# Weights of a decoder trunk stored in DRAM in the order of their loads

### Which function is being tuned?

```python
cond = jax.nn.silu(c)
for i in range(DEPTH):
    mod = (cond @ ada_w[i] + ada_b[i])[:, None, :]              # ada_w: 2 x 2048 x 12288
    sh1, sc1, g1, sh2, sc2, g2 = jnp.split(mod, 6, axis=-1)
    h = rmsnorm(x, norm_mix[i]) * (1.0 + sc1) + sh1
    if i % 2 == 0:
        y = nsa_mla_mixer(h, ...)    # w_in 2048 x 3672, compression 2 x (4096 x 256), w_uq, w_ukv, w_out 2048 x 2048
    else:
        y = fox_mixer(h, ...)        # w_in 2048 x 8208, w_out 2048 x 2048
    x = x + g1 * y
    h = rmsnorm(x, norm_ffn[i]) * (1.0 + sc2) + sh2
    x = x + g2 * swiglu(h, ffn_w1[i], ffn_w3[i], ffn_w2[i])     # 2048 x 5632, 2048 x 5632, 5632 x 2048
return rmsnorm(x, final_norm)
```

### What was edited?

The host stores each weight matrix as a sequence of units: for each unit a block of 128 rows (one for each partition) of 2048 consecutive f32. The two narrow pieces (88 gate and key columns, 16 forget columns) become one block each; the first of them was loaded by two transfers with a semaphore of its own. The units of the two opening vectors are stored in the same way, in addition to `ada_w`, which stays as it was for the row units. Which unit is loaded when, into which buffer and behind which wait is the same.

```diff
+def tiled(w, starts, n, per=4):
+
+    a = w.reshape(-1, per, P, w.shape[-1])
+    return np.ascontiguousarray(np.stack([a[..., s:s + n].transpose(0, 2, 1, 3).reshape(-1, P, per * n) for s in starts]))
...
-        def rows(w, cols, n, per=4, tiles=KT):
-
-            return [(w[k * P:(k + per) * P, cols:cols + n].rearrange("(k p) n -> p k n", p=P), per, n, k)
-                    for k in range(0, tiles, per)]
+        def rows(w, n, per=4):
+
+            return [(w[k], per, n, per * k) for k in range(w.shape[0])]
...
                 if u.kind == "r":
-                    at = D * seg + u.kt0
-                    src = t["ada_w"][layer][P * kt:P * kt + 512, at:at + 512].rearrange("(k p) n -> p k n", p=P)
-                    sp.dma_start(m.RAW[:, slot, :].rearrange("p (k n) -> p k n", n=512), src).then_inc(full, 16)
+                    sp.dma_start(m.RAW[:, slot, :], t["ada_open"][seg, u.kt0 // 512, kt // 4]).then_inc(full, 16)
                     return
                 sp.dma_start(m.RAW[:, slot, :], t["ada_w"][layer][P * kt:P * kt + P, D * seg:D * seg + D]).then_inc(full, 16)
                 return
-            dst = m.w_view(m.RAW, u).rearrange("p (k n) -> p k n", n=u.cols)
-            if isinstance(u.src, tuple):
-                sp.dma_start(dst[:, :, 0:24], u.src[0]).then_inc(full, 16)
-                m[f"kr_full{slot}"].tick(sp.dma_start(dst[:, :, 24:88], u.src[1]), u.kt0, 16)
-            else:
-                sp.dma_start(dst, u.src).then_inc(full, 16)
+            sp.dma_start(m.w_view(m.RAW, u), u.src).then_inc(full, 16)
...
-                        at = slice(512 * up.first, 512 * up.first + 512) if first else bass.ds(i * 512 + 512 * up.first, 512)
+                        at = slice(P * up.first, P * up.first + P) if first else bass.ds(i * P + P * up.first, P)
                         of = m.first_turn[n] if first and up.peel else n
-                        src = (w1 if of < 4 else w3)[512 * (of % 4):512 * (of % 4) + 512, at]
-                        sp.dma_start(m.RAW[:, slot, :].rearrange("p (k n) -> p k n", n=512),
-                                     src.rearrange("(k p) n -> p k n", p=P)).then_inc(m.raw_full[slot], 16)
+                        sp.dma_start(m.RAW[:, slot, :], (w1 if of < 4 else w3)[of % 4][at, :]).then_inc(m.raw_full[slot], 16)
...
-            src = t["ada_w"][0][512 * i:512 * i + 512, D * SH1 + 512 * g:D * SH1 + 512 * g + 512].rearrange("(k p) n -> p k n", p=P)
-            sp.dma_start(m.PRO[:, n % RING, :].rearrange("p (k n) -> p k n", n=512), src).then_inc(m.pro_full[n % RING], 16)
+            sp.dma_start(m.PRO[:, n % RING, :], t["ada_open"][SH1, g, i]).then_inc(m.pro_full[n % RING], 16)
```

More of the change, by code:

```diff
@@ L93, in spread_positions, with laid_out, up @@
     return s
+def tiled(w, starts, n, per=4):
+    a = w.reshape(-1, per, P, w.shape[-1])
+    return np.ascontiguousarray(np.stack([a[..., s:s + n].transpose(0, 2, 1, 3).reshape(-1, P, per * n) for s in starts]))
+def laid_out(a):
+    even, fox = a["even_w_in"][0], a["fox_w_in"][0]
+    gates = np.concatenate([even[:, 2560:2584], even[:, 3608:3672]], axis=1)
+    wide, quads = range(0, D, 512), range(0, FF, 512)
+    def up(w):
+        return np.stack([tiled(w[layer], quads, 512).transpose(1, 0, 2, 3).reshape(4, -1, 2048) for layer in range(2)])
+    return {
+        "even_in": tiled(even, [512 * i + 24 * (i > 4) for i in range(7)], 512), "even_gates": tiled(gates, [0], 88, KT)[0, 0],
+        "even_out": tiled(a["even_w_out"][0], wide, 512),
+        "cmp_in": np.stack([tiled(a["nsa_cmp_w1_" + n][0], [0], 256, 8)[0] for n in "kv"]),
+        "mla_q": tiled(a["mla_w_uq"][0], range(0, 1536, 384), 384), "mla_kv": tiled(a["mla_w_ukv"][0], range(0, 2048, 512), 512),
+        "fox_in": tiled(fox, [*range(0, 3 * D, 512), *range(3 * D + 16, 4 * D + 16, 512)], 512), "fox_f": tiled(fox, [3 * D], 16, KT)[0, 0],
+        "fox_out": tiled(a["fox_w_out"][0], wide, 512),
+        "ffn_1": up(a["ffn_w1"]), "ffn_3": up(a["ffn_w3"]), "ffn_2": np.stack([tiled(a["ffn_w2"][layer], wide, 512) for layer in range(2)]),
+        "ada_open": np.stack([tiled(a["ada_w"][0], range(D * seg, D * seg + D, 512), 512) for seg in (SH1, SC1)])}
 class Unit:
@@ L354, in make_plan @@
         plan = self.plan = Plan()
-        def rows(w, cols, n, per=4, tiles=KT):
-            return [(w[k * P:(k + per) * P, cols:cols + n].rearrange("(k p) n -> p k n", p=P), per, n, k)
-                    for k in range(0, tiles, per)]
-        win, wout, fin, fout = (t[n][0] for n in ("even_w_in", "even_w_out", "fox_w_in", "fox_w_out"))
+        def rows(w, n, per=4):
+            return [(w[k], per, n, per * k) for k in range(w.shape[0])]
         self.prologue, self.scales = [], []
@@ L370, in weight_unit @@
         def weight_unit(c, g):
-            src, nk, cols, kt0 = rows(win, 512 * c, 512)[g]
+            src, nk, cols, kt0 = rows(t["even_in"][c], 512)[g]
             opening[c].append(plan.unit("w", src=src, nk=nk, cols=cols, kt0=kt0))
@@ L383, in make_plan @@
         weight_unit(2, 3)
[L384 to L388, removed]
+        self.even_in = [plan.chunk("even_in", i, rows(t["even_in"][i], 512), buf=i, early=opening[i]) for i in range(3)]
+        self.even_in += [plan.chunk("even_in", i, rows(t["even_in"][i], 512), 4, buf=(i + 1) % 2) for i in range(3, 7)]
+        self.even_in.append(plan.chunk("even_in", 7, [(t["even_gates"], KT, 88, 0)], buf=0))
         self.cmp_in, self.nsa_ada = [[], []], []
-        for i, n in enumerate(("nsa_cmp_w1_k", "nsa_cmp_w1_v")):
-            for src, nk, cols, kt0 in rows(t[n][0], 0, 256, per=8, tiles=32):
+        for i in range(2):
+            for src, nk, cols, kt0 in rows(t["cmp_in"][i], 256, per=8):
                 self.cmp_in[i].append(plan.unit("r", src=src, nk=nk, cols=cols, kt0=kt0))
                 self.nsa_ada.append(plan.unit("a"))
-        self.mla_in = ([plan.chunk("mla", i, rows(t["mla_w_uq"][0], 384 * i, 384, tiles=4), 1, buf=(i + 1) % 2) for i in range(4)]
-                       + [plan.chunk("mla", 4 + i, rows(t["mla_w_ukv"][0], 512 * i, 512, tiles=4), (2, 2, 1, 1)[i], buf=(i + 1) % 2) for i in range(4)])
+        self.mla_in = ([plan.chunk("mla", i, rows(t["mla_q"][i], 384), 1, buf=(i + 1) % 2) for i in range(4)]
+                       + [plan.chunk("mla", 4 + i, rows(t["mla_kv"][i], 512), (2, 2, 1, 1)[i], buf=(i + 1) % 2) for i in range(4)])
         early, self.out_ada, self.out_order = [[], []], [], []
         for n, count in enumerate((0, 1, 1, 1, 2, 1, 1, 2)):
-            src, nk, cols, kt0 = rows(wout, 512 * (n % 2), 512)[n // 2]
+            src, nk, cols, kt0 = rows(t["even_out"][n % 2], 512)[n // 2]
             early[n % 2].append(plan.unit("w", src=src, nk=nk, cols=cols, kt0=kt0))
@@ L401, in make_plan @@
             self.out_order += [early[n % 2][-1]] + self.out_ada[-1]
-        self.even_out = [plan.chunk("out0", i, rows(wout, 512 * i, 512), (0, 0, 5, 0)[i], early=early[i] if i < 2 else ()) for i in range(4)]
+        self.even_out = [plan.chunk("out0", i, rows(t["even_out"][i], 512), (0, 0, 5, 0)[i], early=early[i] if i < 2 else ()) for i in range(4)]
         def ffn(layer, ada_up, ada_down):
@@ L409, in ffn @@
                 for i in range(4):
-                    ws = [(t["ffn_w2"][layer][512 * (first + c):512 * (first + c + 1), 512 * i:512 * i + 512]
-                           .rearrange("(k p) n -> p k n", p=P), 4, 512, 4 * ((c + 1) % n)) for c in range(n)]
+                    ws = [(t["ffn_2"][layer, i, first + c], 4, 512, 4 * ((c + 1) % n)) for c in range(n)]
                     down.append(plan.chunk(f"down{layer}{k}", i, ws, ada_down[k][i]))
@@ L425, in make_plan @@
             for s in range(2):
-                src, nk, cols, kt0 = rows(fin, D * s, 512)[g]
+                src, nk, cols, kt0 = rows(t["fox_in"][4 * s], 512)[g]
                 first[s].append(plan.unit("w", src=src, nk=nk, cols=cols, kt0=kt0))
@@ L429, in make_plan @@
         for s, (kind, part) in enumerate(self.fox_kind):
-            weights = rows(fin, 3 * D, 16, per=KT) if kind == "f" else rows(fin, D * "qkv".index(kind) + 512 * part, 512)
+            weights = [(t["fox_f"], KT, 16, 0)] if kind == "f" else rows(t["fox_in"][4 * "qkv".index(kind) + part], 512)
             self.fox_in.append(plan.chunk("fox", s, weights, 1, buf=2 if kind == "f" else s % 2 if s < 2 else (s + 1) % 2, early=first[s] if s < 2 else ()))
         self.fox_first = sorted(self.fox_in[0].w + self.fox_in[1].w, key=lambda u: u.s)
-        self.fox_g = [plan.chunk("fox_g", i, rows(fin, 3 * D + 16 + 512 * i, 512), (3, 2, 3, 2)[i], buf=i % 2) for i in range(4)]
-        self.fox_out = [plan.chunk("out1", i, rows(fout, 512 * i, 512), (3, 3, 3, 0)[i], buf=i % 2) for i in range(4)]
+        self.fox_g = [plan.chunk("fox_g", i, rows(t["fox_in"][12 + i], 512), (3, 2, 3, 2)[i], buf=i % 2) for i in range(4)]
+        self.fox_out = [plan.chunk("out1", i, rows(t["fox_out"][i], 512), (3, 3, 3, 0)[i], buf=i % 2) for i in range(4)]
```

(8 more changed lines are left out.)

### What does the profiler show before the change?

The page is one execution under the profiler, slowest core; times in us unless marked ns, Lnnn a source line. Parts: engine busy times, 40 slices in busy tenths (PEclk is TensorE's granted clock), DMA queues, the critical chain, the costliest instruction groups (busy, mean ns, idle before and its releaser), DMA issues.

```text
span 2516.7 us, 29148 instructions
## 1 busy us (share of the span) xinstructions
PE 2422.9 (96%) x11664; PEld 1986.2 (79%) x11664; DVE 1701.0 (68%) x1352; ACT 1030.2 (41%) x981; POOL 13.8 (1%) x29
## 2 busy tenths in 40 slices
PE   5899799999999999999999999999999999999998
PEld 3677688778878887888877888888788888888886
DVE  6878977876776667666766666777867554445446
ACT  2234435543333333333544444545433333333334
POOL 0000000000000000000000000000000000000000
PEclk8899989999999999999999999999999999999999
DMA  9979966867886878778878897998678656556553
GB/s 358 354 277 344 328 248 243 308 235 260 314 321 235 295 260 317 248 282 296 228 164 227 194 222 196 271 313 304 237 254 313 233 185 197 186 185 199 184 190 127
DMA packets 266837, 637.68 MB, mean 253 GB/s; under 512 B 16352, under 2 KB 27360, under 8 KB 245360
## 3 DMA queue, kind: packets, MB, share of 16 engines
q1 hardware_dynamic: 264800, 627.35, 75.4%
q0 software_dynamic: 1360, 6.33, 0.7%
q10 hardware_dynamic: 576, 2.59, 0.3%
HBM read 634.10 MB, written 2.13 MB: 253 GB/s over the span
## 4 chain that ended last, share of the span: by engine, by line
PE 82%; DVE 8%; DMA 4%; issue 3%; ACT 2%; SPq 0%; DVEq 0%; ACTq 0%
PE PS L1167 25%; PE PS L1169 24%; PE PS L1168 24%; DVE WLO L1915 2%; ACT WHI L685 1%; DVE ACC L1928 1%; DMA RAW<-in_fox_w_in 1%; DMA PRO<-in_ada_w 1%; DMA RAW<-in_ada_w 1%; DVE ACC L2034 1%; PE PS L1245 1%; PE PS L1752 1%; PE PS L1336 1%; PE PS L1337 1%; DVE WLO L2517 1%
## 5 line engine op out<-in xcount | busy, mean ns | idle before, releaser
L1167 PE MATMUL PS<-WHI,AHI 128*128 128x512 f32 x2024 | 796.0, 393 | 9.7 <-DVE WLO L1915 8.0
L1169 PE MATMUL PS<-WHI,ALO 128*128 128x512 f32 x2024 | 788.9, 390 | 0.0
L1168 PE MATMUL PS<-WLO,AHI 128*128 128x512 f32 x2024 | 788.3, 389 | 0.0
L1915 DVE TENSOR_TENSOR WLO<-RAW,WHI 128x2048 fp32r<-128x2048 f32 (+2 forms) x217 | 492.1, 2268 | 327.1 <-ACT WHI L685 327.1
L685 ACT ACTIVATE WHI<-RAW 128x2048 fp32r<-128x2048 f32 (+2 forms) x217 | 411.9, 1898 | 683.6 <-PE PS L1169 509.6
L2517 DVE TENSOR_TENSOR WLO<-RAW,WHI 128x2048 fp32r<-128x2048 f32 x174 | 398.8, 2292 | 351.0 <-ACT WHI L1008 351.0
L1008 ACT ACTIVATE WHI<-RAW 128x2048 fp32r<-128x2048 f32 x174 | 333.7, 1918 | 577.4 <-PE PS L1169 555.8
L1167 PEld LDWEIGHTS PS<-WHI,AHI 128*128 128x128 f32 x2024 | 380.4, 188 | 92.8 <-DVE WLO L1915 6.9
L1169 PEld LDWEIGHTS PS<-WHI,ALO 128*128 128x128 f32 x2024 | 380.2, 188 | 80.0
L1168 PEld LDWEIGHTS PS<-WLO,AHI 128*128 128x128 f32 x2024 | 380.7, 188 | 76.7
L1167 PE MATMUL PS<-WHI,GHI 128*128 128x512 f32 x864 | 342.0, 396 | 3.9 <-DVE WLO L1915 3.0
(11 more groups left out here) (341 smaller groups left out, 1715.2 us busy)
## 6 DMA issues: line engine op xcount, KB each, us to landing
RAW<-in_ffn_w SPq DMA_DIRECT2D x264, 1024.0 KB, 5.2
RAW<-in_ada_w SPq DMA_DIRECT2D x176, 1024.0 KB, 5.9
RAW<-in_fox_w_in SPq DMA_DIRECT2D x64, 1024.0 KB, 8.5
RAW<-in_even_w_in SPq DMA_DIRECT2D x28, 1024.0 KB, 7.2
PRO<-in_ada_w SPq DMA_DIRECT2D x16, 1024.0 KB, 12.6
RAW<-in_even_w_out SPq DMA_DIRECT2D x16, 1024.0 KB, 5.9
RAW<-in_fox_w_out SPq DMA_DIRECT2D x16, 1024.0 KB, 6.7
RAW<-in_nsa_cmp_w_k SPq DMA_DIRECT2D x4, 1024.0 KB, 6.6
```

What stands on the lines that cost most here:

```text
L1167: mm(dst(tb), xh, whi[:, k, :], start=first and k == 0, stop=False)
L1168: mm(dst(tb), xh, wlo[:, k, :], start=False, stop=False)
L1169: ins = mm(dst(tb), xl, whi[:, k, :], start=False, stop=last and k == nk - 1)
L1915: TT(m.w_view(m.WLO, u), m.w_view(m.RAW, u), m.w_view(m.WHI, u).bitcast(F32), ALU.subtract).then_inc(m["lo_ready"].sem, 1)
```

### How fast was the old version?

| | |
|---|---|
| time, median of 3 runs (lowest to highest) | 2521.2 us (2516.73 to 2522.95) |
| the profiled execution's own time, and its span | 2518.57 us, 2516.7 us |
| TensorE busy | 2422.9 us (96% of the span) |
| VectorE, ScalarE busy | 1701.0 us (68%), 1030.2 us (41%) |
| DMA | 637.68 MB in 266837 packets, mean 253 GB/s |
| packets under 8 KB | 245360 |
| 0 to 63 us | TensorE busy 32.71 us, granted clock 0.86, DMA share 0.98 |
| 63 to 126 us | TensorE busy 54.92 us, clock 0.86, DMA share 0.97, 354 GB/s |
| 126 to 189 us | TensorE busy 58.52 us, clock 0.95, DMA share 0.78, 277 GB/s |
| TensorE's waits for the compression weights (about 300 us) | 4.2 us and 1.7 us |
| 1230 to 1280 us (start of the forgetting stage) | TensorE busy 47.14 of 50 us, DMA share 0.92, 180 GB/s |
| 1280 to 1330 us, 1330 to 1380 us | TensorE busy 46.95 and 47.08 of 50 us |

### What happened to the run time?

The edit saved 0.57% of the run time.

The changed kernel took 2503.7 us (median of 4, 2502.5 to 2504.2), the kernel before beside it 2519.1 us (median of 4, 2516.7 to 2523.0): a ratio of 0.9943, 95% interval 0.9931 to 0.9954, 15 us faster. The profiled executions have spans of 2501.9 us and 2516.7 us.

What follows compares the result with a forecast made beforehand. The prediction took TensorE to bound most of the kernel, with the change acting on transfers alone. 10 us from the opening and 5 us later, 15 in sum, took 2521 us to 2506 us, range 2492 to 2517.

Steps and rivals of the forecast that it cites:

- 10 us for the opening: Opening: faster transfers shorten DMA waits by 7 us and the last wait by some 3 us, 10 us in all.
- 5 us for all the rest: After the opening: compression weight waits (5.9 us) and part of 8.7 us TensorE idle starting the forgetting stage give 5 us.
- 17% off the 41 us of waits for DMA: Opening, chain that ended last: waits of 15.87, 15.13 and 10.05 us shrink with 17% less transfer time, giving 7 us.
- 3 us more for the last wait: Opening: loads that come sooner also shorten the last wait further, by some 3 us.
- The piece prices: Engine time for each piece: 102 ns at 2 KB, 304 ns at 8 KB, so 27 GB/s an engine against 20.
- keeps more from being gained: Opening: the chain runs through VectorE between DMA waits, busy 41.6 of the first 63 us, limiting the gain to 10 us.
- the busy stretches after that give nothing: Busy stretches after the start of the forgetting stage: no gain, since loads there already run ahead of TensorE.
- something behind the engines allows no more than 358 GB/s: Milder rival: a limit behind the engines leaves only the later 5 us, 2516 us; chance of within 0.3%: 0.20.
- one contiguous megabyte is served worse: Slower rival: DRAM serves that region worse, the opening stretches by 10% of 126 us, 2534 us; chance of slower: 0.05.

### Why was the prediction right, and which step of it failed?

The predicted time was 2506 us with a range of 2492 to 2517; measured were 2503.7 us. The direction and the mechanism in general (transfers with less engine time, TensorE idle less) held. How the sum was divided did not: it had 10 us for the opening, which gave 2.1, and 5 us for all the rest, which gave 12.7. That the total came to 15 us all the same was luck, two misses of opposite sign.

**The main cause of the outcome is the forgetting layer's input projection.** Its matrix had rows of 32832 bytes, and 2 KB pieces fetched while it was loaded (1230 to 1580 us) took 152 ns at the mean, where five other layouts of the same matrix, with 2 KB pieces too, gave 94 to 102. Its loads landed late (8.6 us after the issue at the median, 4.9 in the changed kernel), the chain from load to ScalarE to VectorE starved TensorE at the start of the layer, and the clock fell on top. With the new layout for this matrix alone the kernel took 2506.9 us against 2516.8 us; with everything laid out anew but the 512-column units of this matrix it took 2513.9 us against 2516.8 us. Matched matmul by matmul (the start of the nth in one trace against that of the nth in the other), the traces of the two kernels drift apart by 12.1 us in the 166 us from 1219 to 1384 us and by 2.7 us in all the rest. Of the 12.1 us, 7.5 are idle time of TensorE and about 5, an estimate, are the clock: 10.2 us at half speed before, none after.

**The step that failed: 10 us from the opening.** The prediction took 17% off the 41 us of waits for DMA that stand in the chain that ended last, and 3 us more for the last wait. The opening gave 2.1 us. Two parts of the reasoning were off.

The piece prices. The prediction priced a 2 KB piece at 102 ns, from a stretch in which the DMA share was only 0.58 (2100 to 2200 us). In a full queue it is less: from 18 to 36 us the load queue's 3488 pieces took 105.0% of 16 engines' time, 87 ns each. In that stretch the kernel before and the changed kernel read:

```profile
DMA packets 3489, 6.96 MB, mean 386 GB/s; under 512 B 96, under 2 KB 96, under 8 KB 3488
```

```profile
DMA packets 1038, 7.59 MB, mean 421 GB/s; under 512 B 112, under 2 KB 112, under 8 KB 112
```

The change made the queue 9% faster there (421 over 386), not the 20% that the prediction had, 430 GB/s with 8 KB pieces over 358 with 2 KB pieces. The 430 was nearly right, though its price of an 8 KB piece, 304 ns, was what the 102 ns left over; by size the 8 KB pieces took 348 ns from 600 to 1000 us and 314 in the full queue. 358 was a mean over the whole of the first 63 us, with the start and a gap near 46 us in which the queue had less to do (down to 60 GB/s in a slice of 1.6 us). The Trainium skill, "HBM Reference", Specifications (TRN2), says that a core streaming alone measures about 425 GB/s, bounded by its 16 DMA engines. The 421 GB/s agree with it.

The waits in the chain. The chain of the kernel before has three waits for DMA in the opening, 15.87, 15.13 and 10.05 us; in the changed kernel the chain (start us, us, what) has

```profile
2.14 15.33 DMA RAW<-in_ada_open
...
19.88 16.26 DMA PRO<-in_ada_open
...
123.78 9.70 DMA PRO<-in_ada_open
```

41.3 us against 41.1: no 17% at all. Such a wait runs from the issue of one load to its landing, with other loads queued ahead of it and beside it, so faster engines need not shorten it. The second one started earlier instead, at 19.88 us in place of 22.77, and ended at 36.14 us in place of 37.90. After 63 us both kernels moved the same 354 GB/s, the changed one at a DMA share of 0.88 in place of 0.97, so the transfers no longer limited; that the loop of buffers and VectorE does (VectorE busy 52.8 of 63 us in both kernels) fits, but no run shows it by itself. The prediction named VectorE's part of the chain as what "keeps more from being gained", and weighted it too little.

**The later 5 us, and "the busy stretches after that give nothing".** The term of 5 us was for the waits for the compression weights and the start of the forgetting layer. It named the true place and was far too small. TensorE's waits for the compression weights, 5.9 us, fell only to 4.1 us. The start of the forgetting layer, where a DMA share of 0.92 carried 180 GB/s, gave 12.1 us. The prediction had that sign and took it for a part of 8.7 us of idle between 1230 and 1380 us (the rows give 8.8); that the granted clock was 0.93 and 0.97 in two of the three 50 us stretches there was not counted. The rest of the statement, nothing from the busy stretches, held: with matmuls matched one by one, the changed kernel's lead was 14.8 us at 1913 us and still 14.8 us at 2470 us.

**The rivals.** The prediction named two other outcomes. One, that something behind the engines allows no more than 358 GB/s, fell: the queue reached 421 GB/s. The other, that one contiguous megabyte is served worse, fell as well: from 18 to 36 us such blocks came 9% faster.

**What stays open.** It is not known why rows of 32832 bytes are slow. Rows of 32768, 33280 and 41024 bytes, rows of 33280 bytes with each piece starting 64 bytes past a multiple of 512, and one contiguous block all gave 94 to 102 ns for a 2 KB piece. In every layout half of the pieces took 84 ns; with rows of 32832 bytes 27 to 31% of them took over 150 ns, against 4 to 9%. No run varied where the whole matrix starts in DRAM, or tried a distance between 32768 and 32832 bytes or just above. The Trainium skill, "DMA: Bandwidth & Descriptors", Latency and other measured facts, reports that copies with 16 KiB for each partition slow down where the rows lie a large power of two apart (207 GB/s at 512 KiB, 103 at 4 MiB, 214 at 4 MiB and 4 KiB), and advises to pad the row by a few KiB or to lay tiles out contiguously. Both remedies worked here, and so did a padding of only 448 bytes. But of the layouts tried here the one with a power of two, rows of 32768 bytes, was fast, and the slow one was 64 bytes more, so that rule does not explain this case.

### What carries over to other kernels?

Compute GB/s over DMA share for every stage and compare the stages: one with far fewer GB/s at the same share and the same length of piece (here 180 at 0.92, beside 354 at 0.97) may have its data in a bad place, and it is the place to start, ahead of any stage where DMA is merely busy. Before laying all weights out anew, pad that one matrix by some hundred bytes a row: here 448 bytes a row brought 11.9 us in the stretch where whole blocks brought 12.1 (the padding was run with the other weights in blocks, not alone). A DMA piece in the chain of waits is a latency with a queue in it, so do not scale it by the speed of the engines: here the three of the opening stayed at 41 us while the rate of a full queue rose by 9%.

### What did the runs show of the hardware that was not expected?

- One distance between rows, 32832 bytes, made 2 KB pieces take 154 ns at the mean where five other placements took 94 to 102 ns, by holding up 31% of them and not all: the median was 84 ns throughout. At a distance of 33280 bytes a start 64 bytes off the multiple of 512 did not matter.
- Pieces of 8 KB moved little faster than those of 2 KB in a full queue: 421 against 386 GB/s.
- Longer pieces on one queue delay another queue. In the first 18 us the two loads of x (8 KB pieces, ScalarE's queue) run beside the weights. With 2 KB weight pieces they took 10.1 us to land, with 8 KB weight pieces 13.7 us, and ScalarE waited 13.1 us for x instead of 9.1. The DMA issues from 0 to 18 us of the changed kernel (count, KB each, median us to landing):

```profile
X<-in_x ACTq DMA_DIRECT2D x2, 1024.0 KB, 13.7
```

The other seven traces fall on the same two sides: 9.9 us in the one with the opening's 2 KB pieces, 13.2 to 13.4 in the six with 8 KB pieces. It looks as if two full queues share the engines by piece and not by byte; no run isolated that, since these kernels differ in the other weights' pieces as well.
